# Encoder layer on 8 cores: attention scores as pairs of 64-row matmuls, shared mixing weights, a new stage order

**Trace summary.** One profiled execution on the slowest core, in us unless ns is written; L12 is line 12 of the kernel. 1 busy time (PEld: TensorE's weight loads), 2 busy tenths in 40 slices (PEclk: granted clock), 3 DMA queues, 4 the chain that ended last, 5 costly groups with the idle time before them and its releaser, 6 DMA issues.

```text
span 4292.0 us, 57966 instructions; the slowest of 8 cores (4252.4 to 4292.0 us)
## 1 busy us (share of the span) xinstructions
PE 4005.8 (93%) x20756; PEld 1919.7 (45%) x20756; DVE 2569.4 (60%) x4752; ACT 2636.3 (61%) x5220; POOL 309.7 (7%) x228
## 2 busy tenths in 40 slices
PE   6878878899999999999988899999999999999999
PEld 3434433444444444445433344444544444444444
DVE  6667688767756566766658866676665423522522
ACT  5657765687888877888845677788873311311311
POOL 2321034100000000000014300000000000000000
PEclk9989999999999999999999999999999999999999
DMA  7996898659987799977779889988789426625721
GB/s 162 216 175 130 168 214 206 153 156 218 224 158 161 162 221 261 213 157 173 167 187 227 214 187 210 217 198 167 157 169 267 141 75 229 193 79 184 221 81 69
DMA packets 1060366, 769.30 MB, mean 179 GB/s; under 512 B 851696, under 2 KB 988400, under 8 KB 1027696
## 3 DMA queue, kind: packets, MB, share of 16 engines
q1 hardware_dynamic: 1027312, 732.05, 69.1%
q0 software_dynamic: 32768, 33.56, 5.8%
HBM read 485.50 MB, written 130.02 MB: 143 GB/s over the span
## 4 chain that ended last, share of the span: by engine, by line
PE 76%; DMA 13%; ACT 6%; DVE 3%; issue 2%; SPq 0%; POOL 0%; DVEq 0%; ACTq 0%; POOLq 0%
PE pall L389 75%; DMA sb_aT<-sb_p 6%; DMA sb_wr<-sb_wr 4%; ACT sb_p L400 4%; DVE sb_wr L406 2%; ACT sb_wr L400 2%; DMA sb_wr<-w_in 1%; DMA sb_wr<-x 1%; PE pall L546 1%; DMA sb_wr<-rope 0%; DVE sb_sm L627 0%; DMA sb_wr<-rt 0%; DVE sb_p L406 0%; ACT sb_aT L400 0%; ACT L400 0%
## 5 line engine op out<-in xcount | busy, mean ns | idle before, releaser
L389 PE MATMUL pall<-sb_wr 128*128 128x512 bf16 x12672 | 3016.3, 382 | 134.3 <-DVE sb_wr L406 72.6
L389 PEld LDWEIGHTS pall<-sb_wr 128*128 128x128 bf16 x12672 | 1229.1, 98 | 1639.0 <-DVE sb_wr L406 116.5
L400 ACT ACTIVATE sb_p<-pall 128x1024 bf16<-128x1024 f32 x1536 | 1567.6, 1032 | 419.3 <-PE pall L389 277.7
L389 PE MATMUL pall<-sb_kb,sb_qz 128*128 128x512 bf16 x3072 | 919.1, 386 | 81.1 <-ACT sb_p L400 68.1
L406 DVE TENSOR_TENSOR sb_wr<-pall,sb_wr 128x512 f32<-128x512 f32 (+1 forms) x896 | 599.7, 686 | 501.7 <-PE pall L389 452.5
L400 ACT ACTIVATE sb_wr<-pall 128x512 bf16<-128x512 f32 (+3 forms) x784 | 471.8, 606 | 558.0 <-PE pall L389 525.5
L389 PEld LDWEIGHTS pall<-sb_kb,sb_qz 128*128 128x128 bf16 x3072 | 260.7, 98 | 495.7 <-ACT sb_p L400 342.1
L406 DVE TENSOR_TENSOR sb_p<-sb_p 128x2048 bf16<-128x2048 bf16 x384 | 475.8, 1239 | 8.3
L406 DVE TENSOR_TENSOR sb_wr<-sb_wr 128x512 bf16<-128x512 bf16 (+2 forms) x482 | 228.7, 477 | 353.8 <-ACT sb_wr L400 345.7
L406 POOL TENSOR_TENSOR sb_wr<-sb_wr 128x512 f32<-128x512 f32 x192 | 282.1, 1472 | 1863.0 <-DVE sb_wr L406 1839.5
L389 PE MATMUL pall<-sb_aT,sb_vb 128*128 128x256 bf16 x3072 | 378.3, 278 | 18.4 <-DMA sb_aT<-sb_p 15.7
(11 more groups left out here) (49 smaller groups left out, 1234.0 us busy)
## 6 DMA issues: line engine op xcount, KB each, us to landing
sb_wr<-wb_gate SPq DMA_DIRECT2D x48, 1024.0 KB, 9.2
sb_wr<-wb_up SPq DMA_DIRECT2D x48, 1024.0 KB, 6.0
sb_wr<-wb_down SPq DMA_DIRECT2D x48, 1024.0 KB, 5.8
sb_wr<-x SPq DMA_DIRECT2D x48, 512.0 KB, 5.4
sb_vb<-v SPq DMA_DIRECT2D x48, 512.0 KB, 4.5
sb_kb<-k SPq DMA_DIRECT2D x48, 512.0 KB, 5.1
sb_wr<-x SPq DMA_DIRECT2D x12, 2048.0 KB, 12.2
sb_wr<-wb_attn SPq DMA_DIRECT2D x24, 1024.0 KB, 8.0
```

The costliest lines, as they stand in the source:

```text
L389: P.op("pe", lambda e: e.matmul(out, lhsT=lhsT, rhs=rhs, start=start, stop=stop), reads, writes, dur=max(0.08, (n + 4) / 2330.0))
L400: r_ = P.op("act", lambda e: e.activation(out=out, in_=in_, func=func, **kw), reads, writes, dur=max(0.25, (n + 205) / 1200.0), table=tb)
```

**Timings so far.**

| what | value |
|---|---|
| median of 3 runs (lowest to highest) | 4359.99 us (4291.34 to 4568.88) |
| profiled execution, its time | 4293.87 us |
| profiled execution, its span on the slowest core | 4292.0 us |
| spans of the 8 cores | 4252.4 to 4292.0 us |
| TensorE matmuls (PE), busy | 4005.8 us, 93% of the span |
| TensorE weight loads (PEld), busy | 1919.7 us, 45% |
| ScalarE (ACT), busy | 2636.3 us, 61% |
| VectorE (DVE), busy | 2569.4 us, 60% |
| GpSimd (POOL), busy | 309.7 us, 7% |
| chain that ended last | PE 76%, DMA 13%, ACT 6%, DVE 3%, issue 2% |
| bytes moved by DMA | 769.30 MB, mean 179 GB/s |

**Reference program.**

```python
def encoder_layer(x, ...):                      # x: (B, 2048, 1024), 24 sequences in all
    h = rmsnorm(x, g_mix)
    q, k, v, f = split(h @ w_in)                # 1024, 1024, 1024, 512 columns
    q, k = rope(rmsnorm(q, g_q)), rope(rmsnorm(k, g_k))    # 16 maps of 64: 8 heads x 2
    # each head: a = softmax(q0 k0^T / 8) - lam * softmax(q1 k1^T / 8); o = a @ v
    o = rmsnorm(o, g_sub) * (1.0 - lambda_init)
    fr = real(fft2(f, axes=(sequence, channel of a group of 128)))
    gates = sigmoid(h @ w_gate + b_gate)        # 2 x 1024
    x = x + (gates[0] * (o @ w_attn_br) + gates[1] * (fr @ w_four_br)) @ w_out
    h2 = rmsnorm(x, g_mlp)
    return x + square(relu(h2 @ w_up)) @ w_down # 4096 wide
```

**Modification.** Four things change at once. `kb` holds the first 1024 keys in partitions 0 to 63 and the others in partitions 64 to 127, with both maps side by side; `qz` holds the queries of both maps in both halves of the partitions, without zeros. The two matmuls of a score unit then use 64 rows each, one the upper and one the lower half of the array, write to the two banks of the unit, and go out as one block with one wait ahead of it. Their number and their 512 columns stay the same. In stage D the gate, branch and output weights are loaded once for 1024 tokens and not once for each 512, with the buffers laid out anew. The order of the stages has A2 before D00. In stage A the norms run three token tiles ahead of the projections, and 12 weight conversions are issued during the first projection pass. RT4, XPE, QPE and PMUL are empty, so their branches are not taken.

```diff
-ORDER = "A0 C00 A1 D00 C01 D01 C10 A2 C11 D10 D11 C20 D20 C21 D21"
-CONV = (2, 2, 1, 1, 0, 0)
+ORDER = "A0 C00 A1 C01 A2 D00 D01 C10 C11 D10 D11 C20 D20 C21 D21"
+CONV = (1, 1, 1, 1)
+LA = 3
+CONVA = (4, 16)
...
-        kb = [sb("kb%d" % i, [128, SEQ], BF16) for i in range(2)]
+        kb = [sb("kb%d" % i, [128, 2, 1024], BF16) for i in range(2)]
-        qz = [[sb("qz%d%d" % (i, m), [128, 1024], BF16) for m in range(2)] for i in range(2)]
+        qz = [sb("qz%d" % i, [128, 2, 1024], BF16) for i in range(2)]
...
+        def MMB(mms, reads, writes):
+            def go(e):
+                for out, lhsT, rhs in mms:
+                    r_ = e.matmul(out, lhsT=lhsT, rhs=rhs, start=True, stop=True)
+                return r_
+            P.op("pe", go, reads, writes, dur=0.12 + 0.1325 * len(mms)).nm = len(mms)
...
-                        if todo and EMBED_WAIT:
+                        if todo and EMBED_WAIT and ins.nm == 1:
                             emb = todo.pop()
...
+            norms(3)
...
                 for t in range(NT):
+                    if ps == 0:
+                        norms(t + 1 + LA)
...
+                    if s == 0 and ps == 0 and CONVA[0] <= t < CONVA[1]:
+                        convert(1, [x_])
...
-                DMA("sp", kb[hb_][:], k_d[s, h], ...)
-                for m in range(2):
-                    DMA("sp", qz[hb_][m][64 * m:64 * (m + 1), :], q_d[s, h, 64 * m:64 * (m + 1), half * 1024:(half + 1) * 1024], ...)
+                kr = k_d[s, h].rearrange("(m d) (a t) -> a d m t", m=2, a=2)
+                qr = q_d[s, h].rearrange("(m d) t -> d m t", m=2)
+                for a in range(2):
+                    DMA("sp", kb[hb_][64 * a:64 * (a + 1), :, :], kr[a], ...)
+                for a in range(2):
+                    DMA("sp", qz[hb_][64 * a:64 * (a + 1), :, :], qr[:, :, half * 1024:(half + 1) * 1024], ...)
...
                         for j in range(2):
                             sl = 3 + 2 * (un[0] % 2)
                             un[0] += 1
-                            for c in range(2):
-                                MM(bank(sl + c), qz[hb_][m][:, qt * 128:(qt + 1) * 128], kb[hb_][:, (2 * j + c) * 512:(2 * j + c + 1) * 512], True, True, ...)
+                            MMB([sc_mm(sl + a, a, j) for a in range(2)], kq, [bres(sl), bres(sl + 1)])
+                        def sc_mm(bk, a, c):
+                            ra = slice(64 * a, 64 * (a + 1))
+                            return (bank(bk), qz[hb_][ra, m, qt * 128:(qt + 1) * 128], kb[hb_][ra, m, c * 512:(c + 1) * 512])
...
-            mix(0)
-            mix(1)
+            for hf in range(2):
+                bwg = [wl("gate", gi * 2 + hf) for gi in range(2)]
+                ...
+                bwa = wl("attn", hf)
+                if hf == 0:
+                    bwf = wl("four", 0, 4)
+                for c in range(2):
+                    gates(c, hf, bwg)
+                    branches(c, hf, bwa, bwf)
+            ...
+            bwo = [wl("out", ch) for ch in range(2)]
+            for c in range(2):
+                outproj(c, bwo)
```

More of the change, by code:

```diff
@@ L87, in __init__ @@
         self.end = 0.0
+        self.nm = 1
 class Prog:
@@ L286, in emit @@
                 getattr(block, handles[e])(body)
-ORDER = "A0 C00 A1 D00 C01 D01 C10 A2 C11 D10 D11 C20 D20 C21 D21"
-CONV = (2, 2, 1, 1, 0, 0)
+ORDER = "A0 C00 A1 C01 A2 D00 D01 C10 C11 D10 D11 C20 D20 C21 D21"
+CONV = (1, 1, 1, 1)
 CPE = (0,)
 CPEN = 1
-QKPE = 1
+XPE = ()
+QPE = ()
+LA = 3
+PMUL = ()
+DGE = "dve"
+RT4 = ()
+CASTB = 2740000
+QEV = ("dve", "act")
+CONVA = (4, 16)
 XEV = ("dve", "act")
@@ L456, in build_program @@
         D_H2 = (D_X1 + 16384, D_X1 + 20480)
-        D_H = D_H2[1]
         D_UT = D_X1 + 24576
         D_RL = (D_UT + 16384, D_UT + 16896)
[L460 to L466, removed]
+        D_F = (D_UT + 17408, D_X1 + 6144)
+        assert D_F[0] + 2048 <= WN
+        D_O = (D_X1 + 8192, D_X1 + 12288)
+        D_MIX = (D_UT + 4096, D_UT + 8192)
+        D_GB = D_UT + 12288
+        D_HB = ((D_UT + 14336, D_UT + 15360, D_UT, D_UT + 1024), (D_UT + 14336, D_UT + 15360, D_UT + 4096, D_UT + 5120))
         def setup():
@@ L525, in convert @@
                     dst, k, src, res = conv.pop(0)
-                    DMA("pool", dst.rearrange("p (k n) -> p k n", k=k), src, ("cv", ncv[0] % 4), [], [res], 1 << 21, after=after)
+                    DMA("pool", dst.rearrange("p (k n) -> p k n", k=k), src, ("cv", ncv[0] % 4), [], [res], CASTB, after=after)
                     ncv[0] += 1
@@ L534, in wload @@
             dst = wvb(b * SL, SL)
-            DMA(q, dst.rearrange("p (k n) -> p k n", k=k), src, ("ws", b, q), reads, wvc(b * SL, SL), 1 << (20 if q == "sp" else 21), after=after)
+            DMA(q, dst.rearrange("p (k n) -> p k n", k=k), src, ("ws", b, q), reads, wvc(b * SL, SL), (1 << 20) if q == "sp" else CASTB, after=after)
             return b
@@ L574, in norm_tile @@
                 STT(hb, xa, sm[:, 12 + i:13 + i], wvf(A_GB, 2048), ALU.mult, ALU.mult, c_xa + [("smr", ("x", i))] + wvc(A_GB, 2048), c_hb, 1024)
-                if s > 0:
+                if s > 0 and s not in XPE:
                     return DTR(hT[:, :, t * 128:(t + 1) * 128], hb, ("hd", i), c_hb, [("hTt", t)], 64)
-                bk = 3 + t % 3
+                bk = wbank() if s > 0 else 3 + t % 3
                 bt = bank(bk).bitcast(BF16).rearrange("p (k q) -> p k q", k=8)
@@ L583, in stage_a, with norms @@
             marks = []
[L584 to L587, removed]
+            def norms(n):
+                while len(marks) < min(n, NT):
+                    marks.append(norm_tile(len(marks)))
+                    if s == 0 and len(marks) == 3:
+                        setup()
+            norms(3)
             def wload_in(j, after=()):
@@ L610, in stage_a, with qkstore, flushqk @@
                 for nm, c0 in (("k", 1024 + ps * 512), ("q", ps * 512), ("v", 2048 + ps * 512)):
-                    bw[nm] = wload_in(c0 // 512, (marks[4 + nq[nm]],) if ps else ((marks[nq[nm]],) if nm != "k" else ()))
+                    bw[nm] = wload_in(c0 // 512, () if ps else ((marks[nq[nm]],) if nm != "k" else ()))
+                qks = []
+                def qkstore(wi, tg, ps=ps):
+                    so_ = A_ST + (wi * 2 + tg % 2) * 2048
+                    stg = wvb(so_, 2048).rearrange("p (h t) -> p h t", h=4)
+                    dd = (k_d, q_d)[wi][s].rearrange("h p t -> p h t")
+                    DMA("sp", dd[:, ps * 4:(ps + 1) * 4, tg * 512:(tg + 1) * 512], stg, ("qks", wi, tg % 2), wvc(so_, 2048),
+                        [("kq"[wi] + "_d", s, ps, tg)], 524288)
+                def flushqk(keep):
+                    while len(qks) > keep:
+                        tg, tl = qks.pop(0)
+                        i = (tg * 4 + tl) % 2
+                        bk = wbank()
+                        bt = bank(bk).bitcast(BF16).rearrange("p (w k q) -> p w k q", w=2, k=4)
+                        for wi in range(2):
+                            for k in range(4):
+                                TR(bt[:, wi, k, :], wvb(A_QK[wi] + k * 128, 128), wvc(A_QK[wi], 512), [bres(bk)])
+                        for wi in range(2):
+                            so_ = A_ST + (wi * 2 + tg % 2) * 2048
+                            stg = wvb(so_, 2048).rearrange("p (h t) -> p h t", h=4)
+                            CP(stg[:, :, tl * 128:(tl + 1) * 128], bt[:, wi], [bres(bk)], wvc(so_, 2048), 512, eng=QEV[wi])
+                            if tl == 3:
+                                qkstore(wi, tg)
                 for t in range(NT):
                     tg, tl = t // 4, t % 4
+                    if ps == 0:
+                        norms(t + 1 + LA)
                     hread = [("hTt", t)]
@@ L641, in stage_a @@
                         TT(wvb(A_QK[wi], 512).rearrange("p (m d) -> p m d", m=8), t1.rearrange("p (m d) -> p m d", m=8), rb, ALU.mult,
-                           ct1 + [("smr", ("q", wi))], wvc(A_QK[wi], 512), 512)
+                           ct1 + [("smr", ("q", wi))], wvc(A_QK[wi], 512), 512, eng="pool" if s in PMUL else "dve")
                         so_ = A_ST + (wi * 2 + tg % 2) * 2048
                         stg = wvb(so_, 2048).rearrange("p (h t) -> p h t", h=4)
-                        if s > 0 or ps > 0 or not QKPE:
+                        if s > 0 and s not in QPE or s == 0 and ps > 0:
                             DTR(stg[:, :, tl * 128:(tl + 1) * 128], wvb(A_QK[wi], 512), ("qkt", wi), wvc(A_QK[wi], 512), wvc(so_, 2048), 32)
-                        else:
+                        elif s == 0:
                             bk = 6 + wi
@@ L652, in stage_a @@
                             CP(stg[:, :, tl * 128:(tl + 1) * 128], bt, [bres(bk)], wvc(so_, 2048), 512, eng="act")
[L653 to L656, removed]
+                        elif wi == 1:
+                            qks.append((tg, tl))
+                            flushqk(1)
```

(149 more changed lines are left out.)

32 lines of the change are left out of this document (9 added, 23 removed).

**Outcome.** Change in run time: +0.64%.

The change took no time away. The kernel after takes 4319.12 us (median of 5 runs, 4314.03 to 4819.43), the kernel before beside it 4291.34 us (median of 5 runs); the ratio is 1.0064 with a 95% interval of 1.0047 to 1.0082, some 28 us more.

A forecast was written before the change was run, and what follows sets the result against it. TensorE was taken to set the time where attention runs beside a D stage and in the tail. 4292 - 220 (pairs) - 20 (shared weights) - 10 (norms) = 4042 us; predicted 4040 us, 8 times in 10 between 3920 and 4200 us.

The forecast's parts named there:

- A pair needs little more than one slot: Score matmuls in attention: two 64-row matmuls run at once, 0.26 us a pair instead of 0.43 us, saving 260 us.
- Work taken off TensorE beside attention counts nearly in full: Attention beside D stages: tail work moves forward, so 220 us count; part is lost beside A stages, where TensorE already idles.
- The shared mixing weights: Stage D weight loads: halving some traffic shortens DMA queues beside attention, 20 us, though weights already arrive in time.
- The interleaved norms: First stage: may close part of 12 us idle TensorE in 108 us, against 12 more conversions loading DMA; 10 us.
- The way to no gain: Score pairs run one after the other at 0.43 us, waits and denser A stages eat the rest: about 4280 us.

**Why the prediction was wrong.**

The main cause of the outcome: a pair of 64-row matmuls amid full-width ones costs TensorE 0.43 us, just what two 128-row matmuls cost in the kernel before. The two run at once, which saves 0.21 us, and each change between 128-row and 64-row matmuls costs about 0.1 us, one before and one after the pair. With TensorE running nothing but these sequences, four full matmuls and a score unit took 1.29 us in either form; pairs one after another took 0.214 us each. In the whole kernel it is the same: with all of the change the ratio to before is 1.0064, and with the score matmuls alone put back to full width it is 1.0072.

- **A pair needs little more than one slot, 0.26 us with the second load and the wait, 260 us in all.** This is the step that failed. The term was 0.17 us a pair and measured zero. The second weight load and the separate wait, which the estimate did charge, cost nothing: pairs one after another, each with its two loads, took one slot, and with a wait ahead of each pair a repetition of four full matmuls and a pair still took 1.29 us. What was missing is the change of width. In the stretch read before, loads run 0.2 us ahead of their matmuls; after a change of width a load starts with its matmul, once the matmul before it has streamed its columns and about 0.1 us more has passed. The Trainium skill, "TensorEngine Tiling (Array Packing)", section Key Properties, says "Mode switching requires drain", without a price. The trace agrees that a change of width takes time, 0.10 us before a pair and 0.11 us after it; whether the emptying of the array or the uncovered load takes it, these traces don't separate.
- **Work taken off TensorE beside attention counts nearly in full, 220 of 260 us.** This failed too, and by the share measured would have about halved the gain even with cheap pairs. With one of the two score matmuls of each unit left out (330 us of TensorE) the kernel took 4141.42 us, 147 us less, 45%. A busy share of 319.35 of 322 us in a chosen stretch was carried over to all stages; over the whole span the freed time became waits (idle time up by 106 us) and a longer busy time for the work that was left (72 us, at a mean clock of 0.965 and not 0.981). By that share, an estimate, pairs at 0.26 us would have brought about 117 us, a time near 4175 us.
- **The shared mixing weights bring 20 us.** The kernel moves less (709.63 MB instead of 769.30 MB) and gains nothing from it. With both 512-token blocks taken through the output projection one after the other, too few matmuls are left to cover the DMA transposes ahead of the MLP: in the tail TensorE waits 19 us where it waited 0.6 us, though the tail before holds some three such stages too. With the score matmuls put back to full width the same waits are 29 us beside a loss of 31 us (ratio 1.0072). So this term seems to have had the wrong sign, and to be much of the loss of 28 us. That is argued from the waits: the shared weights were not run without the new order of the stages.
- **The interleaved norms close gaps in the first stage, 10 us.** The 12 conversions outweighed it: 833 matmuls in the first 300 us instead of 1239, and a DMA share of 1.09 from 107 to 215 us, before 0.97. This cost the end little: with the conversions put back the first 300 us held 1251 matmuls, and the time stayed (ratio 1.0055, against 1.0064). No gain of the norms shows: the pairs alone, with the norms as before, passed 1252 matmuls there.
- **The way to no gain: pairs one after the other at 0.43 us, about 4280 us.** Price and time came out close, but by luck: the matmuls do overlap, and the changes of width take back what the overlap saves.

Open: the pairs alone, on the kernel before, made it slower by 1.07%, while on top of the other changes they cost nothing. The granted clock was lower there (0.966 against 0.981), but no run shows why.

**What to carry to other kernels.**

Before splitting a matmul over row halves, count the changes of width and not the matmuls: here each way cost 0.1 us, so one pair amid full-width work gains nothing and only runs of pairs gain (four in a row amid 16 full-width matmuls: 1.05 us instead of 1.73 us), if the buffers allow such runs without stalling the reader: with two pairs in a row ScalarE stood still for 0.85 us before an exponential, and the kernel was not faster (ratio 1.0054). Read the cost of an instruction from start to start of its neighbours, not from its own busy time: the score matmuls' busy time fell by a third while their price stayed. Test what a saving on the busiest engine is worth by leaving that work out, before building the clever version.

**What the runs showed of the hardware.**

- Two 64-row matmuls in different halves of the array run at once: 0.214 us a pair where pairs follow each other, against 0.43 us for two in the same half (from 1.50 us a repetition) or at full width. The Trainium skill, "TensorE: Matmul & The Clock Gate", section The mechanism, says that tiles in different row groups overlap; the trace agrees.
- A change between 128-row and 64-row matmuls costs about 0.1 us each way, and the weight load of the new width does not start before its matmul. A separate wait on a semaphore that is already met cost nothing there (1.29 us with and without).
- With half of the score matmuls left out, TensorE's idle time grew from 286.2 to 392.5 us and its mean granted clock fell from 0.981 to 0.965, so part of the saving was paid back in slower matmuls.
